# First mixer: the place of the second quarter of the output projection's convolution half in TensorE's program

### What is the reference?

```python
def _mlstm_chunk_outputs(q, k, v, log_i, log_f, prev):
    ...
    s = jnp.einsum('bhctk,bhcsk->bhcts', qc, kc) * jnp.exp(log_d - m_t[..., None])
    e_int = jnp.exp(a - m_t)
    num = (jnp.einsum('bhcts,bhcsv->bhctv', s, vc)
           + e_int[..., None] * jnp.einsum('bhcvk,bhctk->bhctv', C_prev, qc))
    den = jnp.sum(s, axis=-1) + e_int * jnp.einsum('bhck,bhctk->bhct', n_prev, qc)
    h = num / jnp.maximum(jnp.abs(den), jnp.exp(-m_t))[..., None]
    ...

def _token_mixer(hx, hc, w_in, b_in, b_gate, norm_g, conv_w, conv_b, ln_g, ln_b, w_out, b_out, ctx_out):
    ...
    yx = jnp.concatenate([_mlstm_group_out(hx_m, ox, norm_g),
                          _conv_group_out(ux, conv_w, conv_b, ln_g, ln_b, rows)], axis=-1) @ w_out + b_out

# in the block
x = x + mx[2] * _rms_norm(yx, g_post_mix[l])
hx = _modulate(_rms_norm(x, g_pre_ffn[l]), mx[3], mx[4])
x = x + mx[5] * _rms_norm(_moe_ffn(hx, ...), g_post_ffn[l])
```

### What does the change do?

Turn 2 keeps its quarter ahead of it. The second quarter, which stood ahead of turn 3 of the heads, stands behind it, ahead of the column sums.

```diff
@@ -1305,14 +1305,13 @@
                 c, d = gi // 2, gi % 2
                 if gi < 2:
                     ada_parts(("adb4", "adb5")[gi])
-                else:
-
-                    pe.wait_ge(S["exp_in"], 5 + gi)
-                    if gi == 2:
-                        pe.wait_ge(S["mixT_conv"], 4)
-                        weights("w_out")
-                        pe.wait_ge(S["part_loaded"], 32)
-                    mixed_out(1, (0,), (gi - 2,))
+                elif gi == 2:
+
+                    pe.wait_ge(S["exp_in"], 7)
+                    pe.wait_ge(S["mixT_conv"], 4)
+                    weights("w_out")
+                    pe.wait_ge(S["part_loaded"], 32)
+                    mixed_out(1, (0,), (0,))
                 pe.wait_ge(S["sT_ready"], gi + 1)
                 if gi:
                     pe.wait_ge(S["out_taken"], gi)
@@ -1329,6 +1328,8 @@
                 if gi < 2:
                     seen_largest(gi + 2)
 
+            pe.wait_ge(S["exp_in"], 8)
+            mixed_out(1, (0,), (1,))
             pe.wait_ge(S["ada_rows_ready"], 3)
             column_sums(5, 30, every_kd(ada_rows)).then_inc(S["ada_summed"], 1)
             pe.wait_ge(S["gate_sel"], 4)
```

### What did one profiled run look like?

How to read it: one execution, slowest core, us unless ns; L and a number is a source line. 1 busy time by engine, 2 the same in 40 slices (tenths; PEclk the granted TensorE clock), 3 DMA queues, 4 the chain that set the end, 5 groups by cost and what they waited for, 6 DMA issues and landing times.

```text
span 1403.8 us, 21351 instructions
## 1 busy us (share of the span) xinstructions
PE 1161.4 (83%) x9086; PEld 637.0 (45%) x9086; DVE 350.4 (25%) x929; ACT 187.7 (13%) x385; POOL 87.6 (6%) x118
## 2 busy tenths in 40 slices
PE   5999999999999999999978999998356564665537
PEld 3664455555555555555437488754022121212212
DVE  1598576411111111111103143342010000100002
ACT  1210124211111111111122013031000000000000
POOL 2498000000000000000000000000000000000000
PEclk9999999999999999999998999999788786777878
DMA  9879974789999999999992413959999999999995
GB/s 387 347 306 427 410 334 182 293 335 421 420 420 419 419 421 420 420 419 420 420 431 97 157 84 132 392 206 378 430 426 430 425 428 428 427 429 428 427 425 222
DMA packets 51658, 506.78 MB, mean 361 GB/s; under 512 B 6429, under 2 KB 7621, under 8 KB 10985
## 3 DMA queue, kind: packets, MB, share of 16 engines
q1 hardware_dynamic: 49545, 502.03, 85.9%
q10 hardware_dynamic: 2016, 3.36, 0.7%
HBM read 504.30 MB, written 1.06 MB: 360 GB/s over the span
## 4 chain that ended last, share of the span: by engine, by line
PE 56%; DMA 26%; SPq 11%; DVE 3%; issue 2%; ACT 1%; POOL 1%; DVEq 0%; POOLq 0%; ACTq 0%
SPq L637 9%; PE PS L1623 7%; DMA W<-in_w_expert_gate 6%; PE PS L1798 6%; DMA W<-in_w_expert_up 4%; PE PS L1693 4%; PE PS L1143 4%; PE PS L1633 4%; PE PS L1484 3%; PE PS L1458 3%; PE PS L1812 3%; PE PS L1089 3%; DMA hx<-in_w_expert_down 2%; DMA hx<-in_w_expert_up 2%; DMA W<-in_w_expert_down 2%
## 5 line engine op out<-in xcount | busy, mean ns | idle before, releaser
L1798 PE MATMUL PS<-W,scr 128*32 128x512 f32 x640 | 141.0, 707 | 87.0 <-DMA W<-in_w_expert_gate 23.3
L1798 PE MATMUL PS<-scr 128*32 128x512 f32 x288 | 107.6, 719 | 64.2 <-DMA W<-in_w_expert_gate 32.6
L2327 DVE TENSOR_TENSOR scr<-scr,PS 128x256 f32<-128x256 f32 (+1 forms) x33 | 23.5, 711 | 520.7 <-PE PS L1798 263.3
L1623 PE MATMUL PS<-W,scr 128*32 128x256 f32 (+1 forms) x1968 | 138.7, 384 | 10.1 <-DMA W<-in_we_up 7.7
L1484 PE MATMUL PS<-scr 128*128 128x512 f32 x248 | 114.7, 605 | 0.0
L1623 PEld LDWEIGHTS PS<-W,scr 128*32 128x32 f32 (+1 forms) x1968 | 79.0, 115 | 69.3 <-issue 14.4
L1798 PEld LDWEIGHTS PS<-W,scr 128*32 128x32 f32 x640 | 34.4, 128 | 147.7 <-issue 100.9
L917 ACT COPY scr<-PS 128x512 f32<-128x512 f32 x66 | 38.6, 587 | 410.5 <-PE PS L1458 407.8
L1458 PE MATMUL PS<-scr 128*128 128x128 bf16 x1536 | 92.9, 221 | 0.0
L1458 PEld LDWEIGHTS PS<-scr 128*128 128x128 bf16 x1536 | 90.4, 99 | 1.0 <-issue 0.6
L1812 PE MATMUL PS<-W,scr 128*32 128x512 f32 x288 | 65.9, 678 | 16.0 <-DMA scr<-in_w_expert_down 7.8
(11 more groups left out here) (437 smaller groups left out, 1425.4 us busy)
## 6 DMA issues: line engine op xcount, KB each, us to landing
W<-in_we_up SPq DMA_DIRECT2D x47, 1024.0 KB, 23.5
W<-in_we_gate SPq DMA_DIRECT2D x44, 1024.0 KB, 23.6
W<-in_w_ada SPq DMA_DIRECT2D x10, 4096.0 KB, 14.6
W<-in_w_expert_gate SPq DMA_DIRECT2D x20, 2048.0 KB, 30.0
W<-in_w_expert_up SPq DMA_DIRECT2D x20, 2048.0 KB, 29.6
W<-in_we_down SPq DMA_DIRECT2D x39, 1024.0 KB, 24.1
W<-in_w_expert_down SPq DMA_DIRECT2D x16, 2048.0 KB, 32.4
scr<-in_w_expert_gate SPq DMA_DIRECT2D x10, 2048.0 KB, 26.6
```

What stands on the lines that cost most here:

```text
L1623: m = mm(PS[4 + kind][at:at + size, 0:F1], hTe[:, k, at:at + size], piece_view((g, kind, j))[:, k, :], start=(k == 0), stop=(k == KD - 1))
L1798: m = mm(PS[4 + kind][j * CAP2:(j + 1) * CAP2, :], hTe[:, k, j * CAP2:(j + 1) * CAP2], piece_view2((g, kind, j))[:, k, :], start=(k == 0), ...
```

### How fast was the old version?

| what | before |
|---|---|
| time, median of 3 runs | 1405.82 us |
| time of the profiled execution | 1405.66 us |
| its span in the trace | 1403.8 us |
| PE (TensorE) busy | 1161.4 us, 83% |
| DVE (VectorE) busy | 350.4 us, 25% |
| ACT (ScalarE) busy | 187.7 us, 13% |
| mean DMA rate | 361 GB/s |

### What was predicted before the run?

TensorE was taken to bound the kernel where the change acts. The quarter's 3.63 us less 0.6 us gave 3.0 us later, passed on whole, with the possible 2 us clock loss named separately: 1408.9 us, range 1406.8 to 1411.3.

### What happened to the run time?

About level: a run takes 0.39% more time than it did.

The changed kernel took 1411.12 us (median of 6 runs, 1407.7 to 1415.31) against 1405.43 us for the kernel before on the same chip (median of 6, 1404.06 to 1406.23). The ratio is 1.0039 with a 95% interval of 1.0028 to 1.0050, so it is 3.9 to 7.0 us slower.

What follows compares the result with a forecast made beforehand.

Steps and rivals of the forecast that it cites:

- The order: Between turn 2 and the column sums: quarter's 3.63 us less turn 3's 0.6 us earlier start, 3.0 us later.
- nothing but TensorE's own order stands behind the column sums: From column sums to the norm after the projection: all is TensorE's own order, including block 1's 6.98 us of quarters.
- The fall of the clock: At the new hole ahead of turn 3: if it brings the clock's fall earlier, about 2 us more are lost.
- The step that nothing behind it takes the loss up: Behind the column sums: nothing later absorbs the 3 us; later releases delay the expert weights by as much.
- The rival: Behind the router: a load sets the experts' pace, absorbing TensorE's shift; time about 1406 us; within 0.2% given 0.38.

Runs made afterwards that it cites:

- the quarter split: Changed kernel with two of the second quarter's four products ahead of turn 3, two behind it; 1406.9 us, ratio 1.0015 to the kernel before.

### Why was the prediction right, and what its sum left out?

The forecast was slower by 3.0 us to 1408.9 us, with a range of 1406.8 to 1411.3 us. The measured 1411.12 us is slower and inside, but only 0.2 us under the upper end; in a second set of runs the changed kernel took 1409.96 us. The direction and the main term came from the mechanism. That the point fell short has a cause: the sum had the order of the work alone, and a fall of the clock that the forecast named beside it came as well.

**Main cause.** The quarter was the work that covered VectorE's turn between TensorE's turns 2 and 3. Moved behind turn 3 it no longer covers anything and makes TensorE's chain 3.1 us longer, and it leaves TensorE idle for 2.9 us; in that hole the granted clock fell to half, turn 3 and the moved quarter ran at half clock, and this added 1.1 to 1.8 us net. In two traces of the changed kernel the stretch from turn 2's quarter to the turned heads took 32.65 and 32.82 us, in two of before 27.86 and 28.46 us: 4.6 us more on the mean, against 5.7 and 4.2 us in the medians of the two timed comparisons.

**The order: 3.0 us forecast, 3.1 us measured.** The step said: the quarter's 3.63 us less the 0.6 us by which turn 3 begins earlier. With the moved quarter and three spare products in the hole, all at the full clock, the column sums began 16.48 us behind turn 2's quarter, against 13.35 us before: 3.13 us. Turn 3 in fact began 0.8 us earlier (9.45 against 10.21 us behind turn 2's quarter), but its first pair of products took 0.49 us and not 0.22 us, so about 0.5 us was left of it. That nothing but TensorE's own order stands behind the column sums was right: on the chain of the changed kernel the turned heads follow block 1's quarters at 221.38 us without a wait.

**The fall of the clock: named, about right net, and left out of the sum.** The step said: if the hole brings a fall earlier, about 2 us more are lost. It gave no working for the 2 us. The fall came in both traces of the changed kernel. Turn 2 ran at a clock of 1.00, the window with the hole shows 0.78, and the 9 us behind it 0.50. It cost 20.39 - 16.48 = 3.9 and 20.56 - 16.48 = 4.1 us up to the column sums; in the first trace turn 3 took 2.5 us more and the quarter 1.4 us more. Part of it came back: before, the clock falls at the column sums and gate rows (gate rows 3.58 and 3.57 us, and 1.80 us in the changed kernel), and from the column sums to the turned heads before took 14.51 and 15.11 us, the changed kernel 12.26 us twice. So the fall is not added, it is moved to the front, onto work that it slows more: the column sums, which it partly covered before, took hardly longer for it (3.94 against 3.59 us). 3.9 to 4.1 us were paid, 2.3 to 2.9 us returned, 1.1 to 1.8 us is the net. In the timed runs the kernel with the filled hole took 1407.39 us and the changed kernel, on the same chip, 1409.96 us: filling the hole gave 2.6 us back. That is more than this net, which fits its two traces: the later fall came in one and not in the other (from turn 2's quarter to the turned heads 31.57 us with it and 28.74 us without, 30.2 us on the mean, 2.6 us less than the changed kernel's 32.7). With its own 2 us in the sum the forecast would have been 5.0 us slower, between the 4.2 and 5.7 us measured.

The Trainium skill ("TensorE: Matmul & The Clock Gate", section "What's actually happening") describes a gate that is set by how busy the array has been of late; by that rule a hole is where to look for a fall, and both traces of the changed kernel agree (0.78 with the hole, 0.50 behind it). The fall of before is not explained so simply: it came while TensorE was busy for 8.00 of 8.00 us, and what brought it stays open.

**The step that nothing behind it takes the loss up: borne out by the timed runs.** The medians rose by 5.7 and 4.2 us where the stretch grew by 4.6 us on the mean. The traces do not speak against it, but are weak: from the start of the turned heads to the end of the span the eight traces of all kernels need 1184.4 to 1188.4 us, a scatter nearly as large as the loss, and this does not go with how late the turned heads are. The changed kernel's profiled execution that ended only 2.1 us later than that of before is at the short end of this scatter (1184.5 us, before 1187.7 us), not a proof that the loss was made good. With 3.63 us of spare work ahead of the column sums in the kernel before, the time rose by only 0.7 to 3.4 us. In its one trace the fall at the gate rows did not come (1.80 us), and from turn 2's quarter to the turned heads it took 29.24 us, only 0.8 to 1.4 us more than before. That would explain the small rise without any taking-up later; but this trace is of the fastest of its twelve executions, and for the others it is not shown.

**The rival, that loads behind the router set the pace and the time stays at about 1406 us,** is not borne out: the changed kernel was slower in both comparisons (3.9 to 7.0 us and 3.0 to 6.9 us).

What stays open: single executions of the changed kernel took 1413 to 1415 us, and one with the quarter split 1414.39 us. No trace here is of one of these, and none shows what they spend.

### What carries over to other kernels?

Before work is moved off the place where it stands between two turns of another engine, read what it covers there: its price at the new place is its whole length, less only what it overran the wait. Then ask what clock the engine will have behind the new hole, and price the work that follows at the half clock as a term of the sum, less any later fall that then no longer comes. What the half clock costs depends on the work under it: here the gate rows took twice as long, the column sums hardly longer. Where a change moves such falls about, one trace is one draw: take differences over the stretch, from more than one execution, and let the timed runs decide.

### What did the runs show of the hardware?

More work made the kernel faster: three spare products (2.6 us) in a hole of 2.9 us held the clock at its full level in both traces (1.00 in the 10 us with the filled hole), and the time went from 1409.96 to 1407.39 us. The shorter hole of 0.95 us that is left when half of the quarter stands ahead of turn 3 brought no fall in its one trace (0.42 us a pair of turn 3's products).

The same instructions met the later fall in one execution and not in another: with the hole filled the gate rows took 3.58 us in one trace and 1.80 us in the next, and block 1's quarters 7.89 and 6.87 us. The Trainium skill says in "TensorE: Matmul & The Clock Gate", section "What's actually happening", that what watches the activity runs freely and "doesn't reset when your kernel starts". These two traces, of the same kernel, agree with that, though no run here shows the phase itself.

In the kernel before the fall came within the column sums, matmuls of 30 columns between loads of 128 x 128 weights, in both traces, and lasted through the gate rows; TensorE was busy all the time there (8.00 of 8.00 us from 202 to 210 us). With 3.63 us of 512-column products directly ahead of the same sums it was absent in two traces of three (the spare work ahead of the sums in the kernel before, and the second with the hole filled). That work just ahead of such sums protects what follows is suggested by this, and not shown.
